# Routing in fewer, wider operations with the first gathers inside it, no GpSimd drain between parts, and transfer buffers on 512-byte edges

### What does this kernel compute?

```python
def hier_moe(h, w_group, b_group, w_expert, b_expert, w_gate_e, w_up_e, w_down_e):
    ...
    g_sel = jnp.argmax(group_logits, axis=-1)          # top 1 of 4 groups
    ...
    in_group = jnp.take_along_axis(expert_logits, g_sel[:, None, None], axis=1)[:, 0]
    top_val, top_idx = lax.top_k(in_group, TOP_K_INNER) # top 2 of its 8 experts
    w_inner = jax.nn.softmax(top_val, axis=-1)
    expert_id = g_sel[:, None] * EXPERTS_PER_GROUP + top_idx
    gates = ...
    for e in range(N_EXPERTS):                          # 32 experts, 1024 -> 512 -> 1024
        hid = jax.nn.silu(h @ w_gate_e[e]) * (h @ w_up_e[e])
        out = out + gates[:, e:e + 1] * (hid @ w_down_e[e])
    return out
```

### What was edited?

- `route`: both choices are handled by one operation where there were two; the tables `one`, `both` and the ranks are laid out anew so that one matmul of 160 columns counts over blocks (a scan on VectorE does what repeated matmuls did); place and slot come from one number by its bits; one index table is made by the matmul and the other from it by a shift; the owners of spare slots and the gates come after the indices.
- GpSimd clears the rows' buffer in `route` and issues the first two gathers there, straight from the index table. The buffer and its semaphores are made before `route`, beside `raw`.
- Every block is made with `no_gpsimd_drain=True`.
- `sb_edge` pads so that a buffer begins at a multiple of 512 bytes of a partition: `v_rows`, `qk`, `oT`, `ring`, `w_slots`, `mg_wo`, `raw`, `xg`, `ex_yg`, `fn_two`.

```diff
+    def sb_edge(self, name, shape, dt=F32, ctx=None):
+        at = -(-self.nc.sbuf_base // 32) * 32
+        if at % EDGE:
+            self.sb(name + "_room", [P, (EDGE - at % EDGE) // 4], ctx=ctx)
+        return self.sb(name, shape, dt, ctx)
...
-        with nc.Block() as block:
+        with nc.Block(no_gpsimd_drain=True) as block:
...
             @block.gpsimd
             def _(pool):
+                pool.memset(k.xg[:], 0.0).then_inc(s["cleared"], 1)
                 for sem in done:
                     pool.sem_clear(sem)
+                pool.wait_ge(s["cleared"], 1)
+                pool.wait_ge(s["indexed"], 1)
+                for j in range(2):
+                    gather_rows(k, pool, j, k.index[:, 1, j:j + 1])
...
                 pe.wait_ge(s["chosen"], 3)
-                pe.matmul(rp[:, 0:NBLK * EXPERTS], k.const("before"), both[:].rearrange("p b e -> p (b e)"),
-                          start=True, stop=False, skip_group_check=True)
-                for b in range(NBLK - 1):
-                    pe.matmul(rp[:, (b + 1) * EXPERTS:NBLK * EXPERTS].rearrange("p (b e) -> p b e", e=EXPERTS),
-                              k.const("ones"), both[:, b:b + 1, :].to_broadcast([P, NBLK - 1 - b, EXPERTS]),
-                              start=False, stop=(b == NBLK - 2), skip_group_check=True)
-                for b in range(NBLK):
-                    last = pe.matmul(cp[:, 0:EXPERTS], k.const("ones"), both[:, b, :], start=(b == 0),
-                                     stop=(b == NBLK - 1))
-                last.then_inc(s["ranks"], 1)
+                both_f = both[:].rearrange("p e b -> p (e b)")
+                pe.matmul(cp[:, 0:NE], k.const("ones"), both_f, start=True, stop=True)
+                pe.matmul(rp[:, 0:NE], k.const("later_eq"), both_f, start=True, stop=True).then_inc(s["ranks"], 1)
...
+                link(dve.tensor_tensor_scan(flat_b(upto_b), flat_b(goes_on), cp[:, 0:NE], 0.0, ALU.mult, ALU.add))
+                tt(flat_b(rank), flat_b(upto_b), rp[:, 0:NE], ALU.subtract)
+                count = upto_b[:, :, NBLK - 1:NBLK].rearrange("p e o -> p (e o)")
+                link(dve.tensor_scalar(less[:], count, -1.0, 0.0, ALU.add, ALU.max))
+                link(dve.tensor_scalar(more[:], less[:], FULL_SLOTS, None, ALU.bitwise_and))
+                link(dve.tensor_tensor_scan(upto[:], k.const("ones")[:, 0:EXPERTS], more[:], 0.0, ALU.mult, ALU.add))
+                tt(base[:], upto[:], more[:], ALU.subtract)
+                tt(base[:], base[:], k.const("spare_at"), ALU.add)
...
+                tt(tmp[:], one[:], over[:].rearrange("p e b -> p b e").unsqueeze(1).to_broadcast(
+                    [P, 2, NBLK, EXPERTS]), ALU.mult)
+                link(dve.tensor_reduce(col["sum"][:], tmp[:], axis=AX, op=ALU.add))
+                link(dve.scalar_tensor_tensor(whole["at"][:], col["eid"][:], float(SLOT), col["sum"][:], ALU.mult,
+                                              ALU.add))
+                link(dve.tensor_scalar(whole["slot"][:], whole["at"][:], FULL_SLOTS, None, ALU.bitwise_and))
+                link(dve.tensor_scalar(whole["pos"][:], whole["at"][:], SLOT - 1, None, ALU.bitwise_and))
...
+                dve.wait_ge(s["table"], 1)
+                link(dve.tensor_scalar(k.index[:, 0, 0:ALL_SLOTS], tp[0:SLOT, 0:ALL_SLOTS], float(NONE), None, ALU.add))
+                dve.tensor_scalar(k.index[:, 1, 0:ALL_SLOTS], k.index[:, 0, 0:ALL_SLOTS], 1, None,
+                                  ALU.logical_shift_right).then_inc(s["indexed"], 1)
...
-                dve.memset(xg[:], 0.0).then_inc(s["cleared"], 1)
-                for j in range(2):
-                    lay(from_row, 1, j, j, from_laid[j])
                 passes(dve, gate_up, down, x_next, mix)
...
-        k.qk = k.sb("qk", [P, QK_TILES, TOK])
+        k.qk = k.sb_edge("qk", [P, QK_TILES, TOK])
...
-            k.raw = k.sb("raw", [P, RING_W - RAW_EARLY, HALF], ctx=channel)
+            k.raw = k.sb_edge("raw", [P, RING_W - RAW_EARLY, HALF], ctx=channel)
+            k.xg = k.sb_edge("xg", [SLOT, 2, D], ctx=channel)
+            k.x_in = [k.pool_sem(f"x_rows_in{j}") for j in range(2)]
```

More of the change, by code:

```diff
@@ L68 @@
 HALF = KC // 2 * FF
-NONE = 1 << 20
+EDGE = 512
+NONE = 4096
+FULL_SLOTS = 0xFFFF // SLOT * SLOT
 FAR = 1e30
@@ L95, in constants @@
         "iota": np.broadcast_to(np.arange(SLOT)[None, :], (P, SLOT)),
[L96 to L99, removed]
+        "pair": np.concatenate([(2 * t + q - NONE) * (t < TOK) for q in range(2)], axis=1),
+        "spare_at": np.broadcast_to(SLOT * (EXPERTS - 1 - np.arange(EXPERTS)[None, :]), (P, EXPERTS)),
         "real": (t < TOK),
@@ L1081, in merge @@
         wa, wb = wa_of(k), wb_of(k)
-        wo = k.sb("mg_wo", [P, KC, D], ctx=ctx)
+        wo = k.sb_edge("mg_wo", [P, KC, D], ctx=ctx)
         gate = lambda t: gate_of(k, t, t + 1)[:, 0]
@@ L1464, in route @@
     NR = E_GROUPS + EXPERTS
-    MUL = TOK // SLOT
     BIG = 64.0
+    NE = NBLK * EXPERTS
     done = k.done_semaphores()
@@ L1474, in route @@
         oh_g = small("oh_g", E_GROUPS)
-        oh_k = [small(f"oh{n}", E_PER) for n in range(2)]
+        oh_k = k.sb("rt_oh", [P, 2, NBLK, E_PER], ctx=ctx)
         shifted = small("shifted", E_GROUPS)
@@ L1479, in route @@
         e2 = small("e2", 1)
+        some = small("some", 1)
         by_g = small("by_g", E_GROUPS, E_PER)
@@ L1482, in route @@
         ing2 = small("ing2", E_PER)
[L1483 to L1491, removed]
+        one = k.sb("rt_one", [P, 2, NBLK, EXPERTS], ctx=ctx)
+        tmp = k.sb("rt_tmp", [P, 2, NBLK, EXPERTS], ctx=ctx)
+        both = k.sb("rt_both", [P, EXPERTS, NBLK], ctx=ctx)
+        goes_on = k.sb("rt_goes_on", [P, EXPERTS, NBLK], ctx=ctx)
+        upto_b = k.sb("rt_upto_b", [P, EXPERTS, NBLK], ctx=ctx)
+        rank = k.sb("rt_rank", [P, EXPERTS, NBLK], ctx=ctx)
+        over = k.sb("rt_over", [P, EXPERTS, NBLK], ctx=ctx)
+        col = {n: k.sb("rt_col_" + n, [P, 2, NBLK, 1], ctx=ctx) for n in ("eid", "sum")}
+        whole = {n: k.sb("rt_whole_" + n, [P, 2, NBLK, 1], U32, ctx=ctx) for n in ("at", "pos", "slot")}
+        at_pos = k.sb("rt_at_pos", [P, 2, NBLK, SLOT], ctx=ctx)
+        at_slot = k.sb("rt_at_slot", [P, 2, NBLK, ALL_SLOTS], ctx=ctx)
+        less = k.sb("rt_less", [P, EXPERTS], U32, ctx=ctx)
+        more = k.sb("rt_more", [P, EXPERTS], U32, ctx=ctx)
         upto = k.sb("rt_upto", [P, EXPERTS], ctx=ctx)
@@ L1500, in route @@
         s = {n: k.sem("rt_" + n, ctx) for n in (
-            "chosen", "exped", "ranks",
-            "tables", "slots")}
+            "chosen", "exped", "ranks", "goes_on", "cleared",
+            "slots", "positions", "table", "indexed")}
         own = k.sem("rt_dve", ctx)
-        with nc.Block() as block:
+        with nc.Block(no_gpsimd_drain=True) as block:
             @block.sync
@@ L1526, in _ @@
                 pe.wait_ge(s["chosen"], 3)
-                pe.matmul(rp[:, 0:NBLK * EXPERTS], k.const("before"), both[:].rearrange("p b e -> p (b e)"),
-                          start=True, stop=False, skip_group_check=True)
-                for b in range(NBLK - 1):
-                    pe.matmul(rp[:, (b + 1) * EXPERTS:NBLK * EXPERTS].rearrange("p (b e) -> p b e", e=EXPERTS),
-                              k.const("ones"), both[:, b:b + 1, :].to_broadcast([P, NBLK - 1 - b, EXPERTS]),
-                              start=False, stop=(b == NBLK - 2), skip_group_check=True)
-                for b in range(NBLK):
-                    last = pe.matmul(cp[:, 0:EXPERTS], k.const("ones"), both[:, b, :], start=(b == 0),
-                                     stop=(b == NBLK - 1))
-                last.then_inc(s["ranks"], 1)
-                n = 0
+                both_f = both[:].rearrange("p e b -> p (e b)")
+                pe.matmul(cp[:, 0:NE], k.const("ones"), both_f, start=True, stop=True)
+                pe.matmul(rp[:, 0:NE], k.const("later_eq"), both_f, start=True, stop=True).then_inc(s["ranks"], 1)
+                pe.wait_ge(s["slots"], 1)
                 for q in range(2):
-                    pe.wait_ge(s["slots"], q + 1)
+                    pe.wait_ge(s["positions"], q + 1)
                     for b in range(NBLK):
[L1541 to L1544, removed]
+                        last = pe.matmul(tp[0:SLOT, 0:ALL_SLOTS], at_pos[:, q, b, :], at_slot[:, q, b, :],
+                                         start=(q + b == 0), stop=(q == 1 and b == NBLK - 1))
+                last.then_inc(s["table"], 1)
             @block.vector
@@ L1558, in first_largest @@
                     link(dve.tensor_reduce(low[:], pick[:, :, 0:n], axis=AX, op=ALU.min))
-                    tt(onehot[:], pick[:, :, 0:n], wide(low[:], n), ALU.is_equal)
-                first_largest(lg[:, :, 0:E_GROUPS], E_GROUPS, mx[0], oh_g)
+                    tt(onehot, pick[:, :, 0:n], wide(low[:], n), ALU.is_equal)
+                first_largest(lg[:, :, 0:E_GROUPS], E_GROUPS, mx[0], oh_g[:])
```

(91 more changed lines are left out.)

10 lines of the change are left out of this document (removed).

### What does the profiler show before the change?

One profiled execution on the slowest core, in us unless ns is written; L12 is line 12 of the kernel. 1 busy time (PEld: TensorE's weight loads), 2 busy tenths in 40 slices (PEclk: granted clock), 3 DMA queues, 4 the chain that ended last, 5 costly groups with the idle time before them and its releaser, 6 DMA issues. The chain is left out here.

```text
span 1316.5 us, 13698 instructions
## 1 busy us (share of the span) xinstructions
PE 1115.8 (85%) x5474; PEld 658.3 (50%) x5474; DVE 586.7 (45%) x740; ACT 245.9 (19%) x399; POOL 273.3 (21%) x204
## 2 busy tenths in 40 slices
PE   3999999999987999979999639988888887878770
PEld 2877888888854444436545413333333333333320
DVE  3099999999956556525531441111111111111115
ACT  2022111110224544520021101111111111111112
POOL 1035445544402343310000001111111111111110
PEclk9999999999988999999998759999888889999995
DMA  6969999999927899999947678999999999999935
GB/s 210 384 227 388 375 395 363 407 406 410 334 94 283 332 415 417 406 416 342 271 149 254 249 303 318 405 411 411 408 409 409 413 415 411 408 410 413 412 151 210
DMA packets 104342, 455.71 MB, mean 346 GB/s; under 512 B 13613, under 2 KB 45661, under 8 KB 57445
## 3 DMA queue, kind: packets, MB, share of 16 engines
q1 hardware_dynamic: 72469, 301.43, 58.9%
q0 software_dynamic: 24032, 143.60, 27.8%
q10 hardware_dynamic: 7776, 9.78, 2.2%
HBM read 442.10 MB, written 65.44 MB: 386 GB/s over the span
## 5 line engine op out<-in xcount | busy, mean ns | idle before, releaser
L506 PE MATMUL proj_ps<-hT,w_slots 128*128 128x260 f32 x1472 | 330.0, 385 | 4.4 <-PEq L306 2.2
L506 PEld LDWEIGHTS proj_ps<-hT,w_slots 128*128 128x128 f32 x1472 | 278.7, 191 | 53.8 <-issue 11.4
L1873 PE MATMUL ex_gp<-raw,ex_xT 128*64 128x512 f32 x672 | 166.3, 642 | 44.4 <-DMA raw<-in_w_up_e 43.3
L206 POOL DMA_INDIRECT ring<-in_cache_k_a,run_sb x64 | 136.2, 2128 | 196.0 <-DVE scores L574 168.8
L1825 DVE TENSOR_TENSOR ex_hm<-ex_sg,ex_gp 64x512 f32<-64x512 f32 x32 | 21.7, 679 | 342.5 <-ACT ex_sg L1804 342.5
L567 DVE TENSOR_TENSOR ring<-ring,q_rep 128x2048 f32<-128x2048 f32 x64 | 146.2, 2285 | 42.7 <-ACT q_rep L551 40.3
L574 DVE TENSOR_REDUCE scores<-ring 128x32 f32<-128x2048 f32 x64 | 146.0, 2283 | 0.0
L1873 PEld LDWEIGHTS ex_gp<-raw,ex_xT 128*64 128x64 f32 x672 | 54.6, 147 | 140.9 <-issue 136.1
L1873 PE MATMUL ex_gp<-qk,ex_xT 128*64 128x512 f32 x352 | 93.3, 682 | 25.8 <-DMA qk<-in_w_up_e 24.7
L1775 POOL DMA_INDIRECT pair_rows<-ex_yg,ex_to x32 | 29.6, 924 | 407.1 <-PE ex_xp L1859 397.1
L206 POOL DMA_INDIRECT ring<-in_cache_v_a,run_sb x64 | 72.2, 1127 | 167.1 <-PE at_vp L774 147.8
(11 more groups left out here) (263 smaller groups left out, 1040.2 us busy)
## 6 DMA issues: line engine op xcount, KB each, us to landing
raw<-in_w_down_e SPq DMA_DIRECT2D x53, 1024.0 KB, 29.0
raw<-in_w_gate_e SPq DMA_DIRECT2D x42, 1024.0 KB, 28.8
raw<-in_w_up_e SPq DMA_DIRECT2D x42, 1024.0 KB, 28.5
o_kvs<-in_cache_kv_b SPq DMA_DIRECT2D x39, 1024.0 KB
w_slots<-in_w_in SPq DMA_DIRECT2D x23, 1024.0 KB, 11.9
qk<-in_w_gate_e SPq DMA_DIRECT2D x22, 1024.0 KB, 28.5
qk<-in_w_up_e SPq DMA_DIRECT2D x22, 1024.0 KB, 28.4
qk<-in_w_down_e SPq DMA_DIRECT2D x11, 1024.0 KB, 29.5
```

The lines of the kernel that those rows point to most:

```text
L206: pool.indirect_dma_start(k.ring[:, n % RING, :], None, runs, bass.IndirectOffsetOnAxis(ap=k.run[:, i:i + 1], axis=0), bounds_check=runs.s ...
L506: last = pe.matmul(pp[:, j, half, 0:H], w[:, m % W_PARTS, c, j * P:(j + 1) * P], k.hT[:, c, half * H:(half + 1) * H], start=(c == 0), stop ...
L1873: last = pe.matmul(gp[at:at + SLOT, j], xT[:, c, :], raw_slot(k, slot)[:, c1 * FF:(c1 + 1) * FF], start=(c == 0), stop=(c == KC - 1))
```

### How fast was the old version?

| What | Before |
|---|---|
| Median time of three runs | 1318.13 us (1315.64 to 1321.81) |
| Time of the profiled execution, and its span | 1318.43 us, 1316.5 us |
| TensorE matmuls, VectorE, ScalarE, GpSimd busy | 85%, 45%, 19%, 21% of the span |
| Granted clock of TensorE, mean | 0.932 |
| Moved by DMA in the span | 455.71 MB, 346 GB/s |
| Moved by DMA from 830 to 1290 us | 178.26 MB, 388 GB/s |
| TensorE matmuls busy, 30 to 400 us | 362.93 of 370 us |
| TensorE matmuls busy, 400 to 700 us | 276.06 of 300 us |
| TensorE matmuls busy, 820 to 1300 us | 385.24 of 480 us |

### What did the forecast say?

DMA transfers, some 410 GB/s of mostly expert weights, were taken to bound the kernel where the change acts. Closing the hole (minus 15 to 17 us), drains (perhaps 1) and aligned buffers (perhaps 2) gave 1300 us, range 1290 to 1308.

### Faster or slower?

The edit saved 1.4% of the run time.

The changed kernel took 1300.87 us (median of 6 runs, 1295.71 to 1305.20) against 1319.28 us (6 runs, 1315.64 to 1325.11) for the kernel before: ratio 0.9857, 95% interval 0.9835 to 0.9879. The profiled execution took 1301.92 us, its span is 1300.0 us.

The account below looks back on a forecast made before the run.

Parts of the forecast that it names:

- The routing's chain shrinks and the rows land sooner: Routing: index at 762 us, rows at about 770, first expert matmul at 772 rather than 784.6.
- operations of double width: Routing: two rounds over the choices become one of double width, each operation costing little over its fixed 0.2 us.
- gathers under load: Routing: GpSimd issues both gathers at 762 to 764 us among the weights, taking 7.2 us each, not 3.
- The feared wait behind the 13 MB of queued weights: Rival: gathers land near 786 us, first matmul no earlier, shifted buffers slow the stream by 1%: 1326 us; slower 0.03.
- The hole in the stream closes, minus 15 to 17 us: Weight stream behind the routing, 779 to 822 us: buffers come free before 781 and the hole closes, minus 15 to 17 us.
- Drains, 1 us: Block ends: the missing GpSimd drains give perhaps 1 us.
- Aligned buffers, 2 us: Transfer buffers: aligning them gives perhaps 2 us.
- The other stages keep their time: Stages other than those changed: held by TensorE, they keep their time.

### Why was the prediction right in its time, and wrong in its terms?

The main cause of the gain is that the first expert starts 10.9 us sooner after the routing begins (from there to VectorE's product of its gate and up, `ex_hm`, 38.1 rather than 49.0 us), which closes a hole worth 12.3 us in the weight stream. Leaving out GpSimd's drain at the experts' end gives another 5.6 us. The time, 1300.87 us, was forecast as 1300, but the terms of the sum were sized otherwise and their errors cancelled: that the forecast came so close is luck.

- *The routing's chain shrinks and the rows land sooner.* Forecast: index 16 us into the routing, rows at 24, first expert matmul at 26 instead of 38.7. Measured: 17.0, 25.8 and 27.6. The mechanism and the size were right. Two readings under it were not: the routing before ended at 775.04 us (774.61 + 0.43), not 775.5, so it took 29.2 us; and operations of double width were to cost little over 0.2 us, where those widened from 160 to 320 columns took 0.48 to 0.73 us instead of 0.32 to 0.33. The gathers among the weights took longer than in the idle machine before, 7.9 us from GpSimd's first issue to TensorE's first transpose (766.96 to 774.89) rather than 4.0 (778.79 to 782.75), about the 7.2 us that the forecast took from gathers under load. The feared wait behind the 13 MB of queued weights did not happen: TensorE had its rows at 774.9, while the stream went on without a hole.
- *The hole in the stream closes, minus 15 to 17 us.* This step mis-sized its term. The forecast counted every slice below 410 GB/s from 779 to 822 us as one hole. At 2 us a slice there are two: 12.3 us, which waits for the first rows, and 5.1 us, which waits for the first expert's down matmuls behind the second expert's gate and up. Only the first depends on the routing; the second is 5.2 us in the changed kernel. At the 32nd expert the changed kernel is 12.0 us nearer to its routing's start than the kernel before, of which the closed hole is 9.7 and the aligned buffers, below, are 2.3.
- *Drains, 1 us.* Far too small. A drain here is what a part's end does on GpSimd unless `no_gpsimd_drain=True` is set. With the drains alone taken from the kernel before, the stretch from the last write-back to the last part's loads fell from 9.34 to 3.71 us, and the time to 0.9964 of before. Also, the drain matters at a second place that the forecast did not price: once the gathers are issued inside the routing, a drain at its end holds all engines until GpSimd is through. With all drains put back into the changed kernel, GpSimd idled 8.78 us there, the first expert came 4.8 us later (42.9 against 38.1 us), the end took 9.15 us again, and the time rose by 9.3 us to 1310.15.
- *Aligned buffers, 2 us.* Right against the kernel before: 2.3 us over the 24 experts from the 8th to the 32nd (390.40 to 388.08), 2.5 with the 512-byte edges alone. Single runs scatter by nearly as much (387.69 to 389.85 us in the four kernels with edges), but from 890 to 1230 us all four moved 414 GB/s, and the two kernels with the places of before 412. The forecast also hides a condition. The new routing's tables of constants are 19 columns wider, which alone would have moved the weights' buffers from 128 (`qk`) and 256 (`raw`) bytes past a multiple of 512 to 192 and 320 (by the program's addresses). Without the edges the changed kernel's stream needs 395.07 us for the same 24 experts, at 405 instead of 414 GB/s, and the kernel took 1312.77 us.
- *The other stages keep their time.* Not settled. The profiled changed run began its routing 3.2 us later, at 749.09 us. The eight profiled runs of this study begin it anywhere from 746 to 754 us, with and without the edges. The four kernels without drains have the four latest starts (748.39 to 753.93 us), the four with drains the four earliest (745.87 to 748.26). These are single runs, and the two groups nearly touch, so whether the missing drains lengthen the attention by some of these 3 us stays open.

The parts do not add up, and that is the point of this case. Alone against the kernel before, drains taken out gave 0.9964, edges 0.9979 (0.9954 to 1.0004), and the new routing with its early gathers 1.0005: together 0.52%, about 7 us. All three gave 0.9857, about 19 us. The routing alone looks worthless because the drain took back 5 of its 10.9 us and the moved buffers another 5.5 over the stream, and these two losses are undone by the two other parts.

The Trainium skill, in "DMA: Bandwidth & Descriptors", section "How a descriptor splits into AXI transactions", says that a transfer which starts at a 256-byte address is split into pieces of 256 bytes, and that one which does not start there begins to read at the 256-byte boundary below and fetches bytes that it does not use. It says this of the side that is read; the edges moved only the buffers, which the weights' transfers write, so no run here tests that rule. The pattern of the times is alike: with both groups of weight buffers off 256 (192 and 320) the 24 experts cost 7.0 us more than on the edges, and with only the 5 of 18 in `qk` off (128, the others at 256) 2.3 us, near 5/18 of 7.0, which is 1.9. No run here moved one group alone, nor the weights' buffers without the other eight; what is shown is that the places set the rate, and which buffer matters, and why, is argued.

### What carries over to other kernels?

A part of a change that shows nothing alone may still be most of its gain: ask what takes it back (here a drain behind the transfers just issued, and buffers shifted by a larger table) before dropping it. When a hole in a stream is to be closed, split it by what ends each piece, with slices finer than the work that frees the buffers. And after any change of an early allocation, look at the addresses of the large transfer buffers behind it.

### What did the runs show of the hardware?

- The end of a block with GpSimd's drain took about 9 us where GpSimd had just issued indirect transfers: 8.96 and 8.78 us of idle time on GpSimd behind two gathers, and 9.15 to 9.35 us from the last write-back to the next part's loads. Without the drain the first wait was gone and the second stretch took 3.7 us. At block ends without such transfers just before them the wait differed little: 0.54 us with it and 0.60 without at the routing's start, 1.08 and 1.14 at the end of the old routing.
- The same transfers of 1 MB ran at 414 GB/s into buffers on multiples of 512 bytes and at 405 with ten buffers off them (the weights' at 192 and 320 bytes past), with nothing else changed; with the old routing it was 414 on the multiples and 412 off them (128 and 256). Over 24 experts that is 388 to 390 us, 395 to 396, and 390.
- The rows of an indirect gather issued into a saturated weight stream reached TensorE in twice the time of those of one issued into idle DMA engines (7.9 against 4.0 us from GpSimd's issue to their first transpose), but the gather did not wait for the weights queued ahead of it.
